# Conditioning row on TensorE's column groups, latent heads ahead of the third projection, another order of the first attention steps

**Profiler page.** One profiled execution on the slowest core, in us unless ns is written; L12 is line 12 of the kernel. 1 busy time (PEld: TensorE's weight loads), 2 busy tenths in 40 slices (PEclk: granted clock), 3 DMA queues, 4 the chain that ended last, 5 costly groups with the idle time before them and its releaser, 6 DMA issues.

```text
span 1187.4 us, 13470 instructions
## 1 busy us (share of the span) xinstructions
PE 1098.2 (92%) x5112; PEld 834.1 (70%) x5117; DVE 851.0 (72%) x1545; ACT 461.9 (39%) x795; POOL 25.8 (2%) x30
## 2 busy tenths in 40 slices
PE   2899999988979899999989999999888898999998
PEld 1678887755456588888767888776545666888877
DVE  6877876685988877766477778667678877756544
ACT  2443443211257553443244434322113673534431
POOL 6100000000000000000000000000000000000000
PEclk9999999999989999999999999999999999999999
DMA  9899897655622149887356998964664120976732
GB/s 366 270 385 336 298 339 249 208 167 118 212 72 71 37 173 354 286 291 254 107 180 250 388 327 310 327 218 147 153 213 141 37 71 10 319 234 201 236 117 71
DMA packets 153460, 253.70 MB, mean 214 GB/s; under 512 B 9638, under 2 KB 128052, under 8 KB 145204
## 3 DMA queue, kind: packets, MB, share of 16 engines
q1 hardware_dynamic: 152692, 251.53, 61.7%
q10 hardware_dynamic: 704, 1.30, 0.3%
HBM read 251.76 MB, written 1.05 MB: 213 GB/s over the span
## 4 chain that ended last, share of the span: by engine, by line
PE 73%; DVE 17%; DMA 5%; ACT 2%; issue 2%; SPq 1%; DVEq 0%; ACTq 0%
PE ps L601 11%; PE ps L599 11%; PE ps L600 11%; PE ps L704 7%; PE ps L620 6%; PE ps L624 6%; PE ps L622 6%; PE ps L582 4%; DMA ada<-in_ada_w_dram 4%; PE ps L611 2%; DVE wlo L1371 2%; PE ps L725 1%; PE ps L736 1%; DVE h L1394 1%; DVE sq L1393 1%
## 5 line engine op out<-in xcount | busy, mean ns | idle before, releaser
L599 PE MATMUL ps<-wh,uh 128*128 128x512 f32 x640 | 252.5, 395 | 0.0
L601 PE MATMUL ps<-wlo,uh 128*128 128x512 f32 x640 | 249.5, 390 | 0.0
L600 PE MATMUL ps<-wh,ul 128*128 128x512 f32 x640 | 249.2, 389 | 0.0
L1371 DVE TENSOR_TENSOR wlo<-wide,wh 128x1024 fp32r<-128x1024 f32 x176 | 207.5, 1218 | 11.5 <-ACT wh L991 9.8
L991 ACT CAST wh<-wide 128x1024 fp32r<-128x1024 f32 x176 | 176.0, 1050 | 9.7 <-DMA wide<-in_ffn_w_in_dram 9.7
L1465 DVE TENSOR_TENSOR fa<-fs,ps 128x512 f32<-128x512 f32 x44 | 30.3, 688 | 204.3 <-ACT fs L1021 203.9
L1021 ACT ACTIVATE fs<-ps 128x512 f32<-128x512 f32 x44 | 26.3, 597 | 339.5 <-PE ps L601 325.3
L620 PE MATMUL ps<-th,fh 128*128 128x512 f32 x352 | 140.0, 398 | 0.0
L601 PEld LDWEIGHTS ps<-wlo,uh 128*128 128x128 f32 x640 | 120.1, 188 | 25.5
L624 PE MATMUL ps<-tlo,fh 128*128 128x512 f32 x352 | 137.3, 390 | 0.0
L600 PEld LDWEIGHTS ps<-wh,ul 128*128 128x128 f32 x640 | 120.3, 188 | 24.1
(11 more groups left out here) (280 smaller groups left out, 1243.9 us busy)
## 6 DMA issues: line engine op xcount, KB each, us to landing
wide<-in_ffn_w_in_dram SPq DMA_DIRECT2D x176, 512.0 KB, 5.2
ada<-in_ada_w_dram SPq DMA_DIRECT2D x60, 1024.0 KB, 7.9
tall<-in_ffn_w_out_dram SPq DMA_DIRECT2D x44, 1024.0 KB, 6.4
wide<-in_w_in_dram SPq DMA_DIRECT2D x14, 1024.0 KB, 7.8
tall<-in_w_out_dram SPq DMA_DIRECT2D x8, 1024.0 KB, 7.4
ada<-in_ada_w_dram SPq DMA_DIRECT2D x16, 512.0 KB, 6.0
wide<-in_c_cmp_w_dram SPq DMA_DIRECT2D x4, 1024.0 KB, 10.0
wide<-in_w_in_dram SPq DMA_DIRECT2D x4, 832.0 KB, 8.5
```

What stands on the lines that cost most here:

```text
L599: mm(o, uh[:, k, rows_], wh[:, hsl, :, k, :], start=(k == 0), stop=False, skip_group_check=True)
L600: mm(o, ul[:, k, rows_], wh[:, hsl, :, k, :], start=False, stop=False, skip_group_check=True)
L601: i = mm(o, uh[:, k, rows_], wlo[:, s, :, k, :], start=False, stop=(k == KD - 1), skip_group_check=True)
L1371: tt(wlo[:, n % 2, :, ks, :], raw, wh[:, (n + 1) % 2, :, ks, :].bitcast(F32), ALU.subtract)\
```

**Old kernel.**

| what | value |
|---|---|
| three runs, median | 1193.82 us |
| the profiled execution: its time, its span | 1189.21 us, 1187.4 us |
| TensorE busy | 1098.2 us (92%) |
| VectorE busy | 851.0 us (72%) |
| ScalarE busy | 461.9 us (39%) |
| chain of waits that ended last | PE 73%, DVE 17%, DMA 5%, ACT 2% |
| read from HBM | 251.76 MB, 213 GB/s over the span |
| granted TensorE clock, mean | 0.98 |

**Reference program.**

```python
def reference(x, c, ...):
    cond = silu(c)
    h = x
    for l in range(2):                        # DEPTH
        mod = cond @ ada_w[l] + ada_b[l]      # 1024 -> 9 rows of 1024
        sh1, sc1, g1, sh2, sc2, g2, sh3, sc3, g3 = rows of mod
        u = rms_norm(h, norm_g[l, 0]) * (1 + sc1) + sh1
        h = h + 0.5 * g1 * swiglu(u, ffn_w_in[l, 0], ffn_w_out[l, 0])
        u = rms_norm(h, norm_g[l, 1]) * (1 + sc2) + sh2
        h = h + g2 * hybrid_mixer(u, ...)
        u = rms_norm(h, norm_g[l, 2]) * (1 + sc3) + sh3
        h = h + 0.5 * g3 * swiglu(u, ffn_w_in[l, 1], ffn_w_out[l, 1])
    return h

def hybrid_mixer(u, ...):                     # 256 tokens
    z = split(u @ w_in)
    # A: 4 heads, normed and rotated, window of 128, a sink in the softmax
    # B: q_b = rms_norm(latent q) @ b_w_uq, kv_b = rms_norm(latent kv) @ b_w_ukv,
    #    4 heads of 64 + 32, causal
    # C: 8 heads; keys and values compressed to 15 blocks (silu(blocks @ w1) @ w2):
    p = where(vis, softmax(where(vis, q @ k_cmp, NEG_INF)), 0)
    o_cmp = p @ v_cmp                         # 15 compressed keys
    #    and the same heads over the selected blocks (all of them here) and over a window
    o_c = g0 * o_cmp + g1 * o_slc + g2 * o_win
    return concat(o_a, o_b, o_c) @ w_out
```

**Modification.** The first conditioning row is made on TensorE, in four column groups of 32, from the silu of `c` repeated 32 times; VectorE's eight passes and the sums over transposes go. The small weights and the first gate biases are issued later. In the mixer the latent query and key heads come ahead of the third projection, and the heads of branch A behind them. In attention the key norms, key rotations and compressed scores stand at other steps, and the compressed probabilities take the visibility on a small row instead of the whole score block.

```diff
# the aux banks are taken in this order (four banks in turn)
-AUX = [zk, zv, lat, kvgf, ms0..3, uq0, uq1, ukv0, ukv1, gate, hid, qa, ka, hidt, w2, qb0, qb1, kb0, kb1, kc, ...]
+AUX = [lat, kvgf, zk, zv, ms0..3, uq0, uq1, ukv0, ukv1, gate, hid, qb0, qb1, kb0, kb1, hidt, w2, qa, ka, kc, ...]
-        PREP = ["lat", "qa", "qb", "kb", "kc", "cq", "cr", "ck", "cmp"]
+        PREP = ["lat", "qb", "kb", "qa", "kc", "cq", "cr", "ck", "cmp"]
# SyncE: the gate biases of layer 0 and the small weights of both layers (gn, uq, ukv, w2, gw)
# are issued in the third block of the layer's first feed-forward part
-                    if b == 2 and l and f == 0:
-                        sp.wait_ge(h_ready, norm_at(l - 1, 2, 3))
+                    if b == 2 and f == 0:
+                        if l:
+                            sp.wait_ge(h_ready, norm_at(l - 1, 2, 3))
                         gate_bias(l, 0, 2 * DM)
                         gate_bias(l, 1, 5 * DM)
+                        small_weights(l)
...
-            gate_bias(0, 0, 2 * DM)
-            gate_bias(0, 1, 5 * DM)
# TensorE, start: the first conditioning row
-            turn_rows(0, 0)
-            keep_warm(30)
-            pe.wait_ge(acc_ready, 1)
-            for r in range(4):
-                turn_sums(acc, r * 512, r)
+            pe.wait_ge(cond_ok, 1)
+            for k in range(KD):
+                if 2 <= k < 6:
+                    pe.wait_ge(first_in[k - 2], 16)
+                else:
+                    pe.wait_ge(ada_in[k % 2], 16 if k < 2 else 32)
+                for j in range(4):
+                    i = mm(ps[32 * j:32 * j + 32, 2, :], condr[:, k, :], first[k][:, j * 512:(j + 1) * 512],
+                           start=(k == 0), stop=(k == KD - 1), skip_group_check=True)
+                i.then_inc(wide_first if k in (2, 3) else tall_first if k in (4, 5) else ada_used, 1)
+                if k == 3:
+                    turn_rows(0, 0)
+                elif k >= 4:
+                    keep_warm(4)
+            mm(ps[:, 1, :], zb[:, 0:P], zb[:, :], start=True, stop=True).then_inc(acc_sum, 1)
+            keep_warm(6)
+            turn_sums(arow, 0, 3, 1)
# ScalarE, start
+            A(condr, ps[:, 0, 48:56].unsqueeze(2).broadcast_to([P, KD, 32]), ACT.Silu).then_inc(cond_ok, 1)
...
+            act.wait_ge(acc_sum, 1)
+            nc.scalar.copy(arow, ps[:, 2, :]).then_inc(acc_ready, 1)
...
+                    act.wait_ge(tables, 1)      # was ahead of the first feed-forward part
# VectorE, start
-            for k in range(3):
-                first_piece(k)
             scale_rows(0, 0)
-            for k in range(3, KD):
-                first_piece(k)
-            V.memset(small[:, 0:1], 0.0).then_inc(acc_ready, 1)
-            for r in range(4):
-                dve.wait_ge(mod_ps, r + 1)
-                sum_parts(r, r).then_inc(mod_red, 1)
-            dve.wait_ge(mod_red, 4)
-            unit(msum[:, :], 0, 0).then_inc(mod_ready, 1)
+            dve.wait_ge(mod_ps, 4)
+            unit(ps[:, 3, :].rearrange("p (c j r) -> p j c r", c=4, j=4)[:, :, :, 0], 0, 0).then_inc(mod_ready, 1)
+            dve.sem_inc(mod_red, 4)
# TensorE, mixer
-                for a, name in enumerate(("zk", "zv")):
-                    turn(l, name, ...)
                 pe.wait_ge(prep, prep_at(l, "lat"))
                 turn(l, "lat", ...)
                 turn(l, "kvgf", ...)
+                for a, name in enumerate(("zk", "zv")):
+                    turn(l, name, ...)
                 pe.wait_ge(accm_ready, l + 1)
                 for r in range(4):
                     turn(l, f"ms{r}", ...)
-                project(l, F_A, 512, 0)
                 ...                             # products uq0, uq1, ukv0, ukv1, gate
+                project(l, F_A, 512, 0)
                 ...                             # product hid
-                pe.wait_ge(prep, prep_at(l, "qa"))
-                pairs("qa", qa, (0, 1))
-                doubled("ka", kad, 0)
+                for nm, src in (("qb", qb), ("kb", kb)):
+                    ...                         # transposes of the latent heads
                 ...                             # hidt, w2
                 project(l, F_CQ, 512, 2)
-                for nm, src in (("qb", qb), ("kb", kb)):
-                    ...
+                pe.wait_ge(prep, prep_at(l, "qa"))
+                pairs("qa", qa, (0, 1))
+                doubled("ka", kad, 0)
...
-                    if n == 3:
+                    if n == 4:
                         pe.wait_ge(prep, prep_at(l, "cmp"))
                         turn(l, "cmpt", ...)
# VectorE, mixer: qa and ka (the norm of projection A's heads) behind qb and kb; the scaling
# of lat ahead of zk and zv. ScalarE's copies are in the same new order.
# VectorE, compressed probabilities
-                    link(V.memset(cp, 0.0))
...
-                    link(tt(csc, csc, spread(cst[:, C_VIS:C_VIS + 30]), ALU.mult))
+                    seen = cst[:, C_VIS:C_VIS + 30].rearrange("p (t b) -> p t b", t=NT)[:, :, 0:1]
+                    link(tt(over(2), over(2), seen.broadcast_to([P, NT, C_H]), ALU.mult))
+                    V.memset(cp[:, :, :, NCMP:16], 0.0)
# VectorE, attention steps n = 0, 1, 2, ...
                     if n == 1:
-                        key_ropes(ck)
+                        ck = key_norms()
                     if n == 2:
+                        compressed_scores()
+                    if n == 3:
                         compressed_probs()
...                                             # between: mixed rows, rests, normalise(n)
-                    if n == 0:
-                        ck = key_norms()
                     if n == 1:
-                        compressed_scores()
+                        key_ropes(ck)
```

More of the change, by code:

```diff
@@ L72 @@
 CHUNKS = (F_LAT, F_CMPIN, F_A, F_CQ, F_CK)
[L75 to L78, removed]
+AUX = [("lat", "dve"), ("kvgf", "act"), ("zk", "dve"), ("zv", "dve"), ("ms0", "dve"), ("ms1", "dve"),
+       ("ms2", "dve"), ("ms3", "dve"), ("uq0", "act"), ("uq1", "act"), ("ukv0", "act"), ("ukv1", "act"),
+       ("gate", "dve"), ("hid", "act"), ("qb0", "act"), ("qb1", "act"), ("kb0", "act"), ("kb1", "act"),
+       ("hidt", "act"), ("w2", "act"), ("qa", "act"), ("ka", "act"), ("kc", "act"),
        ("cq0", "act"), ("cq1", "act"), ("cmps0", "dve"), ("cmps1", "dve"), ("cr0", "act"), ("cr1", "act"),
@@ L180, in hybrid_kernel @@
         zc = acc[:, 5056:6016].rearrange("p (a m h b) -> p a m h b", a=2, h=2, m=CL // 2)
+        condr = acc[:, 0:KD * 32].rearrange("p (k r) -> p k r", k=KD)
+        arow = acc[:, 512:1024]
         qa = at("qa", [P, NT, A_H, HD], A_MIX + 0)
@@ L260, in hybrid_kernel @@
                              "pv_ready", "o_ready"))
-        s_out = sem("out")
+        s_out, acc_sum = sem("out"), sem("acc_sum")
         chain_s = sem("chain")
@@ L470, in _, with small_weights @@
                     fill_ada(k if k < 2 else k - 4, ADAW, src)
-            gate_bias(0, 0, 2 * DM)
-            gate_bias(0, 1, 5 * DM)
-            def layer(l):
+            def small_weights(l):
                 bc = lambda ap: ap.partition_broadcast(P)
@@ L487, in layer @@
                 sp.dma_start(gw[:, :], c_gate_w[l]).then_inc(s_small, 16)
+            def layer(l):
                 ffn(l, 0)
@@ L640, in down, with turn_sums @@
                          b == 0, b == NB - 1, down_done if parts[-1] == (1, 1) else None, parts)
-            def turn_sums(src, col, bank):
+            def turn_sums(src, col, bank, first=None):
+                if first is not None:
+                    pe.wait_ge(acc_ready, first)
                 for v in range(4):
                     i = tr(ps[:, bank, v * P:(v + 1) * P], src[:, col + v * P:col + (v + 1) * P], ident)
-                i.then_inc(mod_ps, 1)
+                i.then_inc(mod_ps, 1 if first is None else 4)
             def gate_row(col, bank):
@@ L790, in mixer @@
                 pe.wait_ge(pcopy, l * 10 + 4)
-                for a, name in enumerate(("zk", "zv")):
-                    turn(l, name, [(hh * SEQ + t * P, pz[:, t, 2 * a + hh, :, :].rearrange("p d n -> p (d n)"))
-                                   for hh in range(2) for t in range(NT)])
                 pe.wait_ge(prep, prep_at(l, "lat"))
@@ L797, in mixer @@
                      + [(SEQ + t * P, pgf[:, t, :]) for t in range(NT)])
+                for a, name in enumerate(("zk", "zv")):
+                    turn(l, name, [(hh * SEQ + t * P, pz[:, t, 2 * a + hh, :, :].rearrange("p d n -> p (d n)"))
+                                   for hh in range(2) for t in range(NT)])
                 pe.wait_ge(accm_ready, l + 1)
@@ L836, in doubled @@
                                    for b in range(2) for t in range(NT)])
-                pe.wait_ge(prep, prep_at(l, "qa"))
-                pairs("qa", qa, (0, 1))
-                doubled("ka", kad, 0)
+                for nm, src in (("qb", qb), ("kb", kb)):
```

(76 more changed lines are left out.)

**Estimate beforehand.** The prediction took VectorE to hold the start, and transfers to set its end after the change. Start 6, less 1.5 for issues, plus 2.2 for each of two layers: 9 us off 1193.8, so 1185 us, between 1177 and 1193.

**After the run.** The edit hardly moved the run time (-0.37%).

Over 20 runs of each kernel the change takes 1190.4 us (median) and the kernel before 1194.5 us: ratio 0.9963, 95% interval 0.9952 to 0.9973. The change is faster by about 4.4 us (1194.5 x 0.0037); 9 us were forecast. One of the 20 runs of the changed kernel took 1280.95 us, at a mean granted clock of 0.84, and does not enter the ratio.

What follows compares the result with a forecast made beforehand.

Steps and rivals of the forecast that it cites:

- The start: 6 us won: Conditioning row at the kernel's start: transfers set the end, eighth megabyte near 30, vectors end about 32.5, 6 us won.
- The forecast's way to a slower kernel: Start: column groups run one after another, 28 us from 11, ending at 39 instead of 30; 1199 us, slower 0.07.
- 1.5 us taken back: Third block: the small weights' dozen issues move to where transfers are dense, costing 1.5 us.
- The latent heads ahead of the third projection: Mixer: TensorE's 2.48 us wait for the heads vanishes, but short products wait about 1 us for banks.
- The 1 us of bank waits: Mixer: with the latent heads ahead, short products wait for banks in the open, about 1 us.
- The new attention steps and smaller passes: Attention in each of two layers: new steps and smaller passes give 0.7 us more.
- The sum: Whole kernel: 6 - 1.5 + 4.4 = 9 us off 1193.8, so 1185.

**Why the prediction was wrong.**

It said 9 us faster; 4.4 us were measured (ratio 0.9963, 0.9952 to 0.9973). **The main cause of the outcome: the new start wins about what it was forecast to win or a little more, and the new order of the first attention steps, forecast to win 1.4 us over two layers, loses 3.4 us.** With the start alone changed the kernel took 1187.92 us against 1195.74 us, a gain of 7.8 us (ratio 0.9932, 0.9909 to 0.9956). On another chip the full change took 1189.15 us, and with the attention order put back 1185.76 us: 3.4 us lost by that order.

*The start: 6 us won, limited by the transfers, with four column groups side by side.* The mechanism was right. Eight passes of four groups take 1.06 us for a megabyte, where one pass of the third projection takes 14.12 / 32 = 0.44 us by itself, so the groups run 3.3 times as fast as one after another (8 x 0.44 / 1.06). The last piece was used at 28.94 us ("near 30"), the modulation started at 33.55 instead of 38.66 us, 5.1 us earlier (32.5 was forecast), and the second feed-forward block at 48.19 instead of 53.10. The Trainium skill, page "TensorE: Matmul & The Clock Gate", section "Part 3: Packing small matmuls — row/col tiling", says that products on different column tiles overlap, and gives a speedup of 2.38 for three column tiles; the 3.3 for four groups here agrees with that. The forecast's way to a slower kernel, the groups one after another, didn't happen. (It was priced at 1199 us; its own terms, 1193.8 + 3 + 1.5, give 1198.3.)

*1.5 us taken back for the small weights' dozen issues in the third block.* About the right size at best, and the wrong place. The issues stand at 84.8 to 93.6 us in the profile of the changed kernel, and from the second block's down-projection on the blocks take the same in every profile, with and without them (16.8 us, at the end 19.4 and 19.0). What grew is a wait of TensorE ahead of those issues, for the second block's hidden columns (fa), which VectorE makes right behind a conditioning piece that it waits for: 2.1 to 2.4 us where it was 1.6 to 2.0. That part of the block takes 0.2 to 0.9 us longer a layer, and another 1.6 us or so where the clock falls behind the wait, as it did in 4 of the 12 parts profiled with the new start (0.76 or 0.77 over 7 us) and in none of the four without it. Why the wait grew wasn't tried. In the profile with the start alone, where the clock held, the first feed-forward part of a layer, from its first to its last pass over the down-projection weights, takes 170.57 and 170.71 us where it took 170.22 and 169.92 before: 1.1 us for both layers. The same profile has the start itself 6.5 us shorter (64.48 to 58.00 us up to the first of those passes), so the two terms together come to 5.4 us, at the lower end of what was timed (5 to 11 us); the profile of the full change has the start 4.9 us shorter.

*The latent heads ahead of the third projection: TensorE's wait of 2.48 us vanishes, 1 us of bank waits appears, 1.5 us a layer are left.* The wait did vanish, and the sum is about right by luck: 2.5 us were won in the first mixer and nothing in the second. From the compression product to the compressed scores TensorE takes 44.2 us in both mixers of every profile without this part, and with it 41.5 to 41.7 us in the first mixer and 44.5 to 44.6 us in the second. Start and heads together took 1184.84 us where the start alone took 1187.92 us, 3.1 us less for two layers, with intervals that overlap. The 1 us of bank waits did not show: from its first projection to the compression product the mixer takes 48.9 and 48.8 us in the changed kernel and 49.7 and 48.1 in the one before. What was missed is this: the third projection now ends only 7.6 us ahead of the point where the fourth could start (286.5 and 294.2 in the first mixer), not 14.2 us (287.1 and 301.3), and the fourth's weights can only be fetched into the buffer that the third frees. They are waited for, 0.85 us in the first mixer and 2.08 us in the second, where TensorE also comes out of the wait at the lower clock. With most of the second half of these weights left out the waits were gone and the stretch took 40.7 us in both mixers, 1.0 and 3.9 us less than in the full change. So the heads' new place is worth 3.5 us a layer if the weights are in time. That kernel took 1184.54 us although it has the costly attention order; on that chip the version with start and heads but without that order took 1184.84.

*The new attention steps and smaller passes: 0.7 us a layer won.* This is the step that failed. The kernel before with these alone took 1196.92 us (ratio 1.0013, 0.9997 to 1.0029), and in the full change they cost 3.4 us by the medians (the full change against the same with this order put back). The forecast counted VectorE's work, which did shrink (60.5 instead of 61.2 us busy over this stretch), and didn't follow who waits for its results. The compressed scores are now taken up a step later, and they hold the PSUM bank in which the rotated keys are to be transposed: TensorE waits 3.4 us there. The compressed probabilities come a step later too, and the first mixed-row pass waits 2.2 us for their copy. Without the new order TensorE idles about as long up to that pass (23.31 - 16.74 = 6.6 us, with it 24.34 - 17.48 = 6.9 us) and is at the lower clock for part of that time too (0.78 and 0.77 on average), but its longest waits, 3.1 and 2.5 us, stand ahead of transposes, and the clock is back when the long mixed-row passes, 512 columns each, begin. Now they start at the lower one: the granted clock of the 8 us behind the first of them is 0.64 instead of 1.00 in the second mixer, the passes start every 0.43 instead of 0.23 us, and the stretch from the compressed scores to the end of attention takes 75.8 instead of 72.05 us. Where the clock comes back after eight passes it takes 73.0 us, as with the order alone. By the profiles the order costs 1.9 us alone and 4.6, 5.3 and 7.5 us over both mixers of the three with everything, by the medians 3.4; single executions differ, so the direction is firmer than the size. That the clock is the link is read from the traces: no run kept the clock up with the order in place. The same page of the Trainium skill, section "HAM oscillation — how this bites in real kernels", says that a wait of TensorE for data lets its clock fall, so that the products behind the wait run at the lower rate too; the passes of 0.63 us behind waits of 3.4 and 2.2 us, against 0.39 us at the full clock, agree.

*The sum.* Start 7.8, heads 3.1, attention order -3.4: 7.5 us, against 4.4 over the 20 runs. The first two come from one chip and the third from another, where the full change gained 3.2 us (ratio 0.9973) and the version without the attention order 7.0 us (0.9941); on the first chip that same version gained 10.3 us (0.9914). The intervals are wide enough for the gap (the start alone: 5 to 11 us). The traces point at one place: in the two profiles from the second chip the clock fell behind the wait for the second block's hidden columns in three of four feed-forward parts, about 1.6 us each, and in the three profiles with the new start from the first chip in none of six. Single executions can't show that this is the chip. Which of the two new waits in attention brings the clock down wasn't tried separately.

**What to carry to other kernels.**

When steps of a pipeline are reordered, list for every step not only what it needs but what it holds (a bank, a weight buffer) and who takes that next: of the waits that the change brought, 3.4 us for a bank and 0.85 and 2.08 us for a weight buffer came from a release that moved and not from the work. A wait costs by what stands behind it: ahead of short transposes and scores it was cheap here, ahead of long products that then ran at the lower clock it was paid twice. Test such a bundle part by part: of three parts two were worth 7 to 10 us together, and the third took 3.4 back. And look at every copy of a stage: a part that seemed to win 1.5 us a layer won 2.5 in the first and nothing in the second.

**What the runs showed of the hardware.**

Four column groups of TensorE, 32 wide, run f32 products of 512 columns side by side at 3.3 times the rate of one group after another: eight passes in 1.06 us. The first three pieces took 1.94 us each, although the profile shows a granted clock of 1.00 there; the passes ran like those at the lower clock, and why the record doesn't show it stays open. It cost nothing, as a megabyte took longer to land (the pieces start 2.4 us apart). Where the clock falls repeats in some places and not in others: with the attention order and the new start together the second mixer ran 75.7 or 75.8 us from the compressed scores on in three of three profiles, on two chips, and the first mixer 73.0, 73.6 and 75.8 us. Waits of TensorE of 2.1 to 2.4 us for the second feed-forward block's hidden columns were followed by the lower clock in 4 of 12 cases, and waits of 1.6 to 2.0 us there in none of 4.
